# Moving six small loads from SyncE to ScalarE, and one split ahead of eight copies, in a two-layer encoder

**Profile.** One profiled execution on the slowest core, in us unless ns is written; L12 is line 12 of the kernel. 1 busy time (PEld: TensorE's weight loads), 2 busy tenths in 40 slices (PEclk: granted clock), 3 DMA queues, 4 the chain that ended last, 5 costly groups with the idle time before them and its releaser, 6 DMA issues. The chain is left out here.

```text
span 1421.0 us, 19150 instructions
## 1 busy us (share of the span) xinstructions
PE 1223.1 (86%) x7525; PEld 896.4 (63%) x7525; DVE 586.1 (41%) x1184; ACT 382.8 (27%) x796; POOL 487.5 (34%) x476
## 2 busy tenths in 40 slices
PE   5989999779998793899889999789989889998883
PEld 4867678645554451577678887678867755554551
DVE  4456754411111115464785455785364421111113
ACT  4425551111100012354433355332432211110000
POOL 1222001032222111065886266886371122221110
PEclk8999999789999996799999999999989879999997
DMA  6122015669999997011000111000342679999996
GB/s 217 60 67 75 1 41 211 278 234 382 381 391 382 385 420 272 0 59 60 1 1 1 60 60 60 1 1 1 149 142 89 268 288 377 392 386 381 391 413 234
DMA packets 65546, 270.33 MB, mean 190 GB/s; under 512 B 16556, under 2 KB 16780, under 8 KB 40880
## 3 DMA queue, kind: packets, MB, share of 16 engines
q1 hardware_dynamic: 53920, 247.56, 45.6%
q0 software_dynamic: 11392, 21.00, 4.4%
q10 hardware_dynamic: 144, 0.52, 0.1%
HBM read 262.75 MB, written 23.07 MB: 201 GB/s over the span
## 5 line engine op out<-in xcount | busy, mean ns | idle before, releaser
L816 POOL DMA_INDIRECT y_rows<-arena,idx_i x64 | 64.4, 1006 | 372.1 <-DVE arena L1095 361.6
L1389 PE MATMUL bank<-arena 128*128 128x128 f32 x1088 | 139.3, 284 | 17.4 <-DVE arena L1893 8.1
L1389 PEld LDWEIGHTS bank<-arena 128*128 128x128 f32 x1088 | 129.8, 196 | 30.1 <-DVE arena L1893 11.5
L933 PE MATMUL bank<-ring,arena 128*64 128x256 f32 x1024 | 129.3, 405 | 18.6 <-issue 18.1
L1099 DVE TENSOR_TENSOR arena<-arena,bank 128x128 f32<-128x128 f32 x64 | 18.4, 287 | 289.3 <-ACT arena L1010 285.7
L1010 ACT ACTIVATE arena<-bank 128x128 f32<-128x128 f32 x64 | 17.7, 277 | 388.4 <-PE bank L933 297.8
L933 PEld LDWEIGHTS bank<-ring,arena 128*64 128x64 f32 x1024 | 78.5, 140 | 59.1 <-issue 22.2
L144 PE MATMUL bank<-ring_r,ht_r 128*128 128x512 f32 x288 | 112.7, 391 | 0.0
L1095 DVE COPY arena<-bank 128x512 f32<-128x512 f32 x64 | 44.2, 691 | 144.5 <-PE bank L942 144.5
L142 PE MATMUL bank<-ring_r,arena_r 128*128 128x512 f32 (+1 forms) x228 | 90.7, 398 | 4.8 <-DVE ring_r L166 3.4
L143 PE MATMUL bank<-ring_r,arena_r 128*128 128x512 f32 x224 | 87.7, 392 | 0.0
(11 more groups left out here) (295 smaller groups left out, 2368.6 us busy)
## 6 DMA issues: line engine op xcount, KB each, us to landing
ring<-in_moe_w_down SPq DMA_DIRECT2D x38, 1024.0 KB
ring<-in_moe_w_gate SPq DMA_DIRECT2D x32, 1024.0 KB
ring<-in_moe_w_up SPq DMA_DIRECT2D x32, 1024.0 KB
ring<-in_gdn_w_in SPq DMA_DIRECT2D x8, 2048.0 KB, 9.1
arena<-in_moe_w_down SPq DMA_DIRECT2D x14, 1024.0 KB
arena<-in_moe_w_gate SPq DMA_DIRECT2D x12, 1024.0 KB
arena<-in_moe_w_up SPq DMA_DIRECT2D x12, 1024.0 KB
gain<-in_moe_w_down SPq DMA_DIRECT2D x12, 1024.0 KB
```

What stands on the lines that cost most here:

```text
L816: pool.indirect_dma_start(out=y_rows[l], out_offset=bass.IndirectOffsetOnAxis(ap=idx_i[:, 1, e:e + 1], axis=0), in_=y_out[:, e % RING, :], ...
L933: last = pe.matmul(bank[1][m * SLOTS:(m + 1) * SLOTS, 0:2 * P].rearrange("p (w n) -> p w n", w=2), xgt[:, i, c * SLOTS:(c + 1) * SLOTS], w ...
L1389: last = pe.matmul(bank[b][:, h * P:(h + 1) * P], lhs(h), rhs(h), start=True, stop=True)
```

**Starting point.**

- time, median of three runs: 1430.17 us
- the three runs: 1422.64, 1430.74, 1430.17 us
- the profiled execution: 1422.64 us, span 1421.0 us
- PE busy: 1223.1 us (86%)
- PE weight loads busy: 896.4 us (63%)
- DVE busy: 586.1 us (41%)
- ACT busy: 382.8 us (27%)
- POOL busy: 487.5 us (34%)
- DMA: 270.33 MB, mean 190 GB/s

**Reference program.**

```python
def reference(x, ...):
    for i in range(DEPTH):                       # DEPTH = 2
        h = rmsnorm(x, norm_mix[i])
        if i % 2 == 0:
            x = x + windowed_attention(h, attn_w_in, q_gain, k_gain, sink, attn_w_out)
        else:
            x = x + gated_deltanet(h, gdn_w_in, gdn_conv, a_log, dt_bias, o_gain, gdn_w_out)
        h = rmsnorm(x, norm_ffn[i])
        x = x + hierarchical_moe(h, w_group, b_group, w_expert, b_expert, w_gate, w_up, w_down)
    return x

def windowed_attention(h, w_in, q_gain, k_gain, sink, w_out):
    q, k, v = split(h @ w_in)                    # 16 query heads, 4 key/value heads, width 64
    q, k = rmsnorm(q, q_gain), rmsnorm(k, k_gain)
    scores = q @ k.T * dh ** -0.5 - slope * dist    # |t - s| <= 128
    p = softmax(scores, with sink)
    return (p @ v) @ w_out

def gated_deltanet(h, w_in, conv_w, a_log, dt_bias, o_gain, w_out):
    qkv, z, a, b = split(h @ w_in)               # a and b: the last 32 columns
    q, k, v = split(silu(short_conv(qkv, conv_w)))
    g = -exp(a_log) * softplus(a + dt_bias); beta = sigmoid(b)
    o = scan_forward(q, k, v, g, beta) + scan_backward(q, k, v, g, beta)
    return (rmsnorm(o, o_gain) * silu(z)) @ w_out
```

**Patch.** In `attention_dve` the second half of the third panel's split goes ahead of all eight `copy_qk` instead of standing between the sixth and the seventh. `loads_gdn` (five loads) and the load of the second layer's mixer gain are issued by ScalarE after the last head, instead of by SyncE during the attention. The load of the second layer's expert gain is issued by ScalarE after `gdn_act`, instead of by SyncE behind the last two panels.

```diff
--- before.py
+++ after.py
@@ -560,17 +560,11 @@
                     squares(i, t)
                     if t:
                         normalise(dve, 4 * i + t - 1, j, t - 1)
-                    if t == 2 or (t == 3 and i == 0):
+                    if t in (2, 3):
                         split_low(dve, i + 1, (2 * t - 4, 2 * t - 3))
-                    if t == 3 and i == 1:
-                        for m in range(2):
-                            copy_qk(dve, m)
                 normalise(dve, 4 * i + TT - 1, j, TT - 1)
                 if i == 1:
-                    for m in range(2, 6):
-                        copy_qk(dve, m)
-                    split_low(dve, 2, (2, 3))
-                    for m in range(6, 8):
+                    for m in range(8):
                         copy_qk(dve, m)
             for h in range(A_HEADS + 3):
                 for n in range(TT):
@@ -1252,15 +1246,15 @@
         def heads_of(b):
             return b[:, :].rearrange("p (h n) -> p h n", h=HH)
 
-        def loads_gdn(sp):
-            sp.dma_start(ab_w[:, :, :], rows(ap["gdn_w_in"][0])[:, :, 4 * D:]).then_inc(const_in, 16)
-            sp.dma_start(g_rows[:, 0:NB], ap["gdn_a_log"].rearrange("a d h -> a (d h)").to_broadcast([P, NB])
-                         ).then_inc(const_in, 16)
-            sp.dma_start(g_rows[:, NB:2 * NB], ap["gdn_dt_bias"].rearrange("a d h -> a (d h)").to_broadcast([P, NB])
-                         ).then_inc(const_in, 16)
-            sp.dma_start(g_rows[:, 2 * NB:], ap["gdn_o_gain"].to_broadcast([P, B_DK])).then_inc(const_in, 16)
-            sp.dma_start(conv_rows[:, :], ap["gdn_conv"][0].rearrange("k (m p) -> (k m) p", p=P)
-                         ).then_inc(const_in, 16)
+        def loads_gdn(act):
+            act.dma_start(ab_w[:, :, :], rows(ap["gdn_w_in"][0])[:, :, 4 * D:]).then_inc(const_in, 16)
+            act.dma_start(g_rows[:, 0:NB], ap["gdn_a_log"].rearrange("a d h -> a (d h)").to_broadcast([P, NB])
+                          ).then_inc(const_in, 16)
+            act.dma_start(g_rows[:, NB:2 * NB], ap["gdn_dt_bias"].rearrange("a d h -> a (d h)").to_broadcast([P, NB])
+                          ).then_inc(const_in, 16)
+            act.dma_start(g_rows[:, 2 * NB:], ap["gdn_o_gain"].to_broadcast([P, B_DK])).then_inc(const_in, 16)
+            act.dma_start(conv_rows[:, :], ap["gdn_conv"][0].rearrange("k (m p) -> (k m) p", p=P)
+                          ).then_inc(const_in, 16)
 
         def units():
 
@@ -2049,11 +2043,6 @@
             for j in range(2):
                 load_panel(sp, 3 + j, rows(ap["attn_w_out"][0])[:, :, j * PANEL:(j + 1) * PANEL],
                            (a["proj"], 4 * j + 8))
-                if j == 0:
-                    sp.wait_ge(const_in, CONSTS_IN)
-                    loads_gdn(sp)
-            sp.wait_ge(a["sums"], 12)
-            sp.dma_start(gain2, ap["norm_mix"][1:2, :].to_broadcast([P, D])).then_inc(gain_in[0], 16)
             moe_first(sp, 0)
             moe_sync(sp, 0)
             w_in, w_out = rows(ap["gdn_w_in"][0]), rows(ap["gdn_w_out"][0])
@@ -2072,7 +2061,6 @@
             for i in range(2):
                 load_panel(sp, GB + 8 + i, w_out[:, :, i * PANEL:(i + 1) * PANEL],
                            (g["zp"], 4 * i + 4))
-            sp.dma_start(gain[:, 0, :], ap["norm_ffn"][1:2, :].to_broadcast([P, D])).then_inc(gain_in[1], 16)
             moe_sync(sp, 1)
             read_back(sp, 1)
             for t in range(TT):
@@ -2125,6 +2113,8 @@
             act.wait_ge(const_in, CONSTS_IN)
             attention_act(act)
             act.wait_ge(a["heads"], A_HEADS)
+            act.dma_start(gain2, ap["norm_mix"][1:2, :].to_broadcast([P, D])).then_inc(gain_in[0], 16)
+            loads_gdn(act)
             for t in range(TT):
                 turn_act(act, 1, t)
             project_back_act(act, 0, 1)
@@ -2140,6 +2130,8 @@
                     turn_act(act, 3, t - 1)
             turn_act(act, 3, TT - 1)
             gdn_act(act)
+            act.wait_ge(g["zp"], 8)
+            act.dma_start(gain[:, 0, :], ap["norm_ffn"][1:2, :].to_broadcast([P, D])).then_inc(gain_in[1], 16)
             for t in range(TT):
                 turn_act(act, 4, t)
             split_high(act, GB + 9)
```

**Outcome.** Run time went up by 0.69%.

| | before | after |
|---|---|---|
| time, median of 12 runs each | 1423.87 us | 1434.77 us |
| lowest and highest | 1420.33 to 1430.74 us | 1430.99 to 1442.09 us |
| ratio after / before | | 1.0069, 95% interval 1.0049 to 1.0090 |
| span of the profiled execution | 1421.0 us | 1434.6 us |
| DVE, ACT busy | 586.1, 382.8 us | 586.5, 383.1 us |

The kernel became slower by 0.69%, that is 1423.87 * 0.0069 = 9.8 us (7.0 to 12.8 us). With the runs made beside those of the changed kernel the median of before came down from 1430.17 to 1423.87 us; all comparisons from here on use ratios. Neither the bytes nor the vector work changed. Time went into a wait.

A forecast was written before the change was run, and what follows sets the result against it. VectorE was taken to set the pace at the heads' start, and ScalarE's copies to hold TensorE after them. Terms of 0 us plus 2.4 us on 1430.17 gave about 1432.6 us; predicted 1432 us, range 1423 to 1442 us.

The forecast's parts named there:

- a loss of 2.4 us: After the heads, ScalarE's first copy of the turned rows starts near 211.4 us instead of 209.02 us: 2.4 us late.
- The moved split counts 0 us: Start of the heads: the split (2.35 us) stays ahead of the last copy, VectorE's sum before TensorE resumes is unchanged: 0 us.
- Taking the loads from SyncE wins nothing: Five load issues for the second mixer leave SyncE, whose next load waits until 115 us anyway: nothing won.
- The issues stand on the path: Six issues on ScalarE between heads and first copy, about 3.2 us from 208.2 us; delay passes to the end.
- about 0.5 us for each issue: ScalarE after the heads: five of six issues take about 0.5 to 0.67 us, the a_log broadcast 0.5 us.
- the stall of 4.31 us on SyncE: The a_log broadcast took 4.31 us on SyncE, standing behind the 2 MB panel and the 1024 pieces of ab_w.
- ScalarE's queue holds no panel: Reason given for taking 0.5 us for the a_log broadcast on ScalarE, against 4.31 us on SyncE.
- the slow way: After the heads: 4.31 us issue stalls again, TensorE held some 6 us more, clock some 12 us; near 1449 us; over 1% slower: 0.08.
- The last gain row costs nothing: The last gain row is issued while ScalarE is idle: 0 us.

**Why the prediction was right in its range, and wrong in its main term.**

The main cause of the measured 0.69% is that six DMA issues were put on ScalarE ahead of the copies for which TensorE waits, and that four of them stalled behind the 1024 pieces of ab_w while 4 MB of expert weights were on the move. ScalarE was held for 10.5 us, TensorE idled 10.97 us instead of 1.22 us, and its clock fell. With the six loads back on SyncE the ratio to the kernel before was 0.9987 (0.9965 to 1.0009); with the same six issues kept on ScalarE but behind the copies it was 1.0003 (0.9985 to 1.0022).

- **The forecast was no measurable change, 1432 us within 1423 to 1442 us.** The time, 1434.77 us, lies inside, and below 1% slower. But the sum held a loss of 2.4 us, and the ratio says 9.8 us (7.0 to 12.8 us): the change is a measurable loss. That the forecast came within 3 us of the time is luck: it started from 1430.17 us, the median of three runs, 6.3 us above the later median of twelve, and its loss was 7.4 us too small. The same range around 1423.87 + 2.4 us would have ended near 1436 us, only 1 us above the time.
- **The moved split counts 0 us.** The reason given was that VectorE sets the pace and its work ahead of TensorE's third projection is the same in either order. The size held: from the same reduction of VectorE (65.44 us before, 66.37 us after) to the end of its last copy it is 15.4 us in both, to the start of the projection 15.44 us before and 15.70 us after, and the kernel that kept the moved split but had the six loads on SyncE showed no loss. The path did not stay as described: before, TensorE idled 1.35 us for the last copy; after, it idles 4.41 us instead of 2.70 us ahead of the second transposes, and its own transposes and score products are what ends last ahead of the projection.
- **Taking the loads from SyncE wins nothing.** It held; SyncE's next load still waited for its place in the ring, until 115.42 us before and 116.59 us after.
- **The issues stand on the path, ahead of ScalarE's first copy, and the delay passes on to the end.** This mechanism was right. The copy was late. In the profiled executions the half of the output projection came 13.09 us later than before (1.16 us of it from ahead of the issues), the refill of the first expert slot 13.23 us later, and the whole span was 13.6 us longer: nothing was made up.
- **The step that failed is the size: about 0.5 us for each issue, also for a_log, since "ScalarE's queue holds no panel".** The forecast had put the stall of 4.31 us on SyncE down to the 2 MB panel and the 1024 pieces of ab_w, and then counted only the panel as gone, although the pieces moved to ScalarE's queue too. No panel was needed. Behind the 1024 pieces of ab_w, with expert weights in flight on SyncE's queue, the four small loads took 1.91, 2.67, 2.47 and 2.32 us. With ab_w issued last all six took 3.19 us, and ScalarE held TensorE back by 2.40 us, the predicted figure; with ab_w second again but the expert weights held back until the six loads had landed (one execution) they took 3.6 us. The forecast also left out what else used the DMA engines at that moment. The Trainium skill (DMA: Bandwidth & Descriptors, Issuing engines are not separate DMA queues) states that loads started by different engines run on the same 16 DMA engines and interleave. The trace agrees: ab_w landed after 14.2 us beside the weights and after 3.7 us without them.
- **The clock was left out of the sum.** It was named only for the slow way, at 12 us. It cost 2.2 us in the changed kernel, 1.22 us in the second transposes at 1.2 GHz and 0.96 us in the projection until its half. With ab_w last, where only the predicted 2.4 us of delay were left, the clock fell all the same and cost another 2.3 us, so the predicted mechanism at its predicted size would have been worth 4.7 us, not 2.4 us. The way to be slower that the forecast called the strongest, near 1449 us, named the right two causes. But it let one issue stall where four did, and held TensorE for some 6 us more than before, where it was 9.75 us; and its 12 us for the clock were over five times the 2.2 us measured.
- **The last gain row costs nothing.** It held: the issue took 0.37 us at 1067.76 us, and ScalarE's next copy, at 1073.66 us, waited 5.31 us for TensorE as it had waited 5.30 us before.

What stays open: how deep the queue is, in pieces or bytes. The runs show that an issue stalled behind 1024 pieces of 128 bytes and the 512 KB of the mixer gain, that behind the gain without those pieces none did (0.45 to 0.57 us with ab_w last), and not how few pieces would have been enough.

**What to carry to other kernels.**

An issue of a load on a computing engine is an instruction of that engine, and its length is not a constant: read it in the trace beside the traffic of that moment. Put it into a gap of the engine, not at a handover; here the same six issues cost 0.7% ahead of four copies and nothing measurable behind them. Where several loads have to go out at once, send the one with many small pieces last: here all six issues then took 3.19 us instead of 10.53 us. And when a wait is added in front of TensorE, add what the lower clock takes afterwards, here 2.2 to 2.3 us.

**What the runs showed of the hardware.**

One and the same issue, the 8 KB broadcast of a_log, took 0.45 us with only the mixer gain's row (512 KB) ahead of it in its queue, 0.66 us behind the pieces of ab_w with the expert weights held back, 1.91 and 3.44 us behind them beside expert weights, and 4.31 us on SyncE behind them and a 2 MB panel. The recorded length of an issue is therefore partly a wait. The Trainium skill (Perfetto Trace Analysis, DMA Instruction — HWDGE) states that the record holds the wait for the descriptor generator, the use of it, and the issuing engine's own semaphore updates, but not the movement of the data. The traces agree in that the record holds a wait and ends before the landing: 1.91 us for the issue of a_log in the changed kernel, 13.7 us to its landing. In the changed kernel SyncE's last issue of that group ended at 211.57 us, and ScalarE's went on stalling until 219.9 us, so it was not waiting for SyncE's issues to be made.

TensorE's granted clock after a wait differed from case to case. After the last head, the second transposes ran at 1.00 after 1.22 us of idling (before), and at 0.50 after 3.62 us (ab_w issued last) and after 10.97 us (changed kernel). Ahead of the heads it was 0.62 over the transposes that followed 2.70 us of idling (before, 74.6 to 77.6 us) and 0.55 over those that followed 4.41 us (changed kernel, 77.2 to 80.6 us). After the last head the longer wait did not cost more by the clock than the shorter one: 2.2 us after 10.97 us, 2.3 us after 3.62 us.
